# History of pooling group 3 through a buffer of its own, the samples' last states in one step, and decay broadcasts one step ahead

**Profile.** How to read it: one execution, slowest core, us unless ns; L and a number is a source line. 1 busy time by engine, 2 the same in 40 slices (tenths; PEclk the granted TensorE clock), 3 DMA queues, 4 the chain that set the end, 5 groups by cost and what they waited for, 6 DMA issues and landing times.

```text
span 2411.8 us, 38019 instructions; the slowest of 8 cores (2402.7 to 2411.8 us)
## 1 busy us (share of the span) xinstructions
PE 2249.0 (93%) x13170; PEld 1103.0 (46%) x13170; DVE 1076.8 (45%) x2060; ACT 958.9 (40%) x1729; POOL 645.1 (27%) x664
## 2 busy tenths in 40 slices
PE   6999999998999999999999988898986999999996
PEld 2444444444444444434555444454543555445553
DVE  2121477777722412145221467777776423422134
ACT  3110477888321311145110267777773311311124
POOL 2001145554210000022000127777662100000003
PEclk9999899999999999999999989999987999999998
DMA  9846323342676754667634716787768764443422
GB/s 153 110 64 77 88 27 43 38 51 38 79 90 121 105 71 65 88 138 153 125 52 63 130 54 135 146 162 143 152 157 155 104 117 70 71 70 53 71 45 79
DMA packets 246697, 226.42 MB, mean 94 GB/s; under 512 B 50832, under 2 KB 213104, under 8 KB 246384
## 3 DMA queue, kind: packets, MB, share of 16 engines
q0 software_dynamic: 207248, 139.78, 44.9%
q1 hardware_dynamic: 39264, 84.22, 11.3%
HBM read 323.58 MB, written 40.15 MB: 151 GB/s over the span
## 4 chain that ended last, share of the span: by engine, by line
PE 76%; DVE 8%; ACT 7%; issue 5%; DMA 1%; POOL 1%; SPq 0%; DVEq 0%; ACTq 0%; POOLq 0%
PE bank L363 76%; DVE sb_xn L1210 1%; DVE sb_arena L1396 1%; DVE sb_arena L1372 1%; ACT sb_arena L930 1%; DMA sb_arena<-xT 1%; DVE sb_arena L1210 1%; ACT sb_arena L985 1%; ACT sb_arena L884 1%; ACT sb_arena L807 1%; DVE sb_arena L1325 1%; ACT sb_arena L892 1%; ACT sb_arena L958 1%; DMA sb_arena<-pool 1%; POOL sb_arena L1720 1%
## 5 line engine op out<-in xcount | busy, mean ns | idle before, releaser
L363 PE MATMUL bank<-sb_xn,sb_wsl 128*128 128x512 bf16 (+1 forms) x5232 | 1035.4, 353 | 27.2 <-ACT sb_arena L1028 11.8
L363 PEld LDWEIGHTS bank<-sb_xn,sb_wsl 128*128 128x128 bf16 x5232 | 472.4, 99 | 531.7 <-issue 69.8
L363 PE MATMUL bank<-sb_arena 128*128 128x512 bf16 (+6 forms) x3432 | 527.2, 302 | 73.7 <-ACT sb_arena L985 23.0
L363 PE MATMUL bank<-sb_arena,sb_wsl 128*128 128x512 bf16 (+1 forms) x2096 | 406.0, 349 | 1.1 <-DVE sb_arena L1587 0.9
L363 PEld LDWEIGHTS bank<-sb_arena 128*128 128x128 bf16 (+2 forms) x3432 | 253.6, 100 | 317.3 <-issue 120.9
L1220 DVE TENSOR_TENSOR sb_arena<-bank,sb_arena 128x512 bf16<-128x512 f32 (+1 forms) x220 | 134.2, 611 | 479.7 <-PE bank L363 477.1
L828 ACT ACTIVATE sb_arena<-bank 128x512 f32<-128x512 f32 (+1 forms) x220 | 117.0, 533 | 505.5 <-PE bank L363 474.6
L363 PEld LDWEIGHTS bank<-sb_arena,sb_wsl 128*128 128x128 bf16 x2096 | 190.5, 99 | 200.6 <-issue 3.6
L363 PE MATMUL bank<-sb_xn,sb_arena 128*128 128x512 bf16 (+1 forms) x1168 | 225.9, 349 | 1.7 <-DVE sb_xn L1210 1.5
L807 ACT ACTIVATE sb_arena<-sb_arena 128x512 bf16<-128x512 f32 (+1 forms) x200 | 100.3, 556 | 287.3 <-DVE sb_arena L1232 220.3
L1232 DVE SCALAR_TENSOR_TENSOR sb_arena<-bank,sb_arena 128x512 f32<-128x512 f32 (+1 forms) x80 | 48.9, 611 | 244.8 <-PE bank L363 244.8
(11 more groups left out here) (152 smaller groups left out, 1937.4 us busy)
## 6 DMA issues: line engine op xcount, KB each, us to landing
sb_wsl<-w_gu POOLq DMA_DIRECT2D x25, 1024.0 KB, 17.5
sb_wsl<-w_in POOLq DMA_DIRECT2D x48, 512.0 KB, 12.2
sb_arena<-ssm SPq DMA_DIRECT2D x32, 512.0 KB, 6.8
o_ssm_s<-sb_arena SPq DMA_DIRECT2D x32, 512.0 KB, 7.2
sb_arena<-w_gu POOLq DMA_DIRECT2D x13, 1024.0 KB, 14.5
sb_wsl<-w_d POOLq DMA_DIRECT2D x9, 1024.0 KB, 11.6
sb_wsl<-w_in POOLq DMA_DIRECT2D x32, 256.0 KB, 12.7
hscr<-sb_arena SPq DMA_DIRECT2D x4, 2048.0 KB, 9.8
```

The lines of the kernel that those rows point to most:

```text
L363: return e.matmul(out, l, r, start=start, stop=stop)
```

**Timings so far.**

| what | before |
|---|---|
| median of 3 runs | 2413.38 us (2409.79 to 2702.61) |
| the profiled execution, its own time | 2413.32 us |
| its span on the slowest core | 2411.8 us (cores 2402.7 to 2411.8) |
| granted TensorE clock, by core | 0.970 to 0.976 |
| PE busy | 2249.0 us, 93% |
| VectorE / ScalarE / GpSimd busy | 45% / 40% / 27% |
| chain that ended last, by engine | PE 76%, DVE 8%, ACT 7%, issue 5%, DMA 1% |
| load of one block of four sample states on GpSimd's queue (1795 to 1846 us) | 5.3 us to landing |

**Computes.**

```python
def _layer(x, p, ssm0, conv0, pool0, pos0, ...):
    h = x + 0.5 * _swiglu(_rmsnorm(x, norm_ffn1), w_ffn1_gu, w_ffn1_down)
    u = _rmsnorm(h, norm_mix)
    z, xbc, dt_raw, v, gates = jnp.split(u @ w_in, cuts, axis=-1)
    ext = jnp.concatenate([conv0, xbc], axis=1)
    xbc = jax.nn.silu(conv_b + sum(ext[:, k:k + l] * conv_w[k] for k in range(CONV_W)))
    xs, Bm, Cm = jnp.split(xbc, ...)                     # 8 groups of 4 heads, state 128
    dt = jax.nn.softplus(dt_raw + dt_bias)
    y, h_last = _ssd(xs, dt, A, Bm, Cm, h0)              # chunks of 128, decay exp(a_cs[t] - a_cs[s])
    y = _rmsnorm((y + d_skip * xs) * jax.nn.silu(z), norm_ssd)   # per group
    a_branch = y @ w_ssd_out
    pooled, new_pool = _pool(v, pool0, pos0)             # mean over windows 2, 4, 8, 16, minus v
    b_branch = (per_group(pooled, w_pool_group) * pool_scale) @ w_pool_out
    h = h + (g0 * a_branch + g1 * b_branch) @ w_o        # g = sigmoid(gates)
    h = h + 0.5 * _swiglu(_rmsnorm(h, norm_ffn2), w_ffn2_gu, w_ffn2_down)
    h = h + jax.nn.sigmoid(_rmsnorm(h, norm_ple) @ w_ple_gate) * (p @ w_ple)
```

**Patch.** The history of pooling group 3 is loaded into `hist3`, in the room of a state buffer whose last store is done, and GpSimd copies it into `vb`. In step 16 the last samples' four blocks of states are all handled; before, two of them waited for step 17, and their group norm moves from step 18 to 17. The decay broadcasts of a unit (`decay`, on TensorE and VectorE) move from the step that uses them into the end of the step before; with them `decay_w` goes first on ScalarE, the group norm's sum goes ahead of projection 4 on TensorE, `y_add` follows `y_out` on VectorE, and the samples' `lbm` moves into the step before on GpSimd.

```diff
...
         VL = 1039 + 368
-        self.vb = [carve(A + 9216 + i * 12288, [2, VL]) for i in range(2)]; self.gs01 = carve(A, [2, NT]); self.pw = [carve(R, [2, VL + 1]), carve(R + 35328, [2, VL + 1])]
+        self.vb = [carve(A + 9216 + i * 12288, [2, VL]) for i in range(2)]; self.hist3 = carve(A + 9344, [2, 368]); self.gs01 = carve(A, [2, NT]); self.pw = [carve(R, [2, VL + 1]), carve(R + 35328, [2, VL + 1])]
         self.t16 = carve(BT + 12288, [32])
...
         for b in (0, 2):
-            pd = k.take(pe, ('dS', u, q, b), k.narrow if q % 2 or (un.g, q) == (7, 2) else k.dense)
+            pd = k.take(pe, ('dS', u, q, b), k.narrow if q % 2 else k.dense)
             for bb in range(2):
...
             if u1:
-                decay(u1, (0, 1))
-            if un:
-                proj(un, (0,))
-            if u1:
-                decay(u1, (2, 3))
                 decay_pair(u1, (0, 1))
             if un:
-                proj(un, (1,))
+                proj(un, (0, 1))
             if s0:
...
                 y_state(s1, 0)
-            if s2:
+            if s2 and i < 17:
                 y_state(s2, 2)
+            if u2:
+                group_norm(u2, k.narrow)
+            if s3 and i < 18:
+                group_norm(s3, k.narrow)
+            if i == 17 and sb.s:
+                group_norm(s2, (7,))
             if un:
                 proj(un, (4,))
-            if u2:
-                group_norm(u2, k.narrow)
-            if s3:
-                group_norm(s3, k.narrow if i < 18 else (7,))
+            if un and i:
+                decay(un, (0, 1))
             if un:
...
                 dt_turn(sb, sb.parts[0])
+            if un and i:
+                decay(un, (2, 3))
             if s1:
                 y_state(s1, 1)
-            if s2:
+            if s1 and i == 16:
+                y_state(s1, 2)
+                y_state(s1, 3)
+            if s2 and i < 17:
                 y_state(s2, 3)
             if un:
                 conv(un)
             if s0:
                 conv_s(s0)
+            if i == 0:
+                decay(un, (0, 1, 2, 3))
             if i == 16 and sb.first:
...
                 act.wait_ge(pool_done, ('vtail', s, gi))
+                if s and gi == 2:
+                    act.wait_ge(pool_done, 'hist3')
                 if gi < 2:
...
                 if np_ < n:
-                    act.wait_ge(k.pool0_in[gi % 2], ('pool0', gi))
+                    if gi == 3:
+                        act.wait_ge(pool_done, 'hist3')
+                    else:
+                        act.wait_ge(k.pool0_in[gi % 2], ('pool0', gi))
                     i = e.copy(vb[:, c, 1039:1407].rearrange("p (b t) -> p b t", t=23)[:, :, 15:23], p[:, np_:n].rearrange("p (b t) -> p b t", t=8))
...
             if u1:
+                decay_w(u1)
                 decay_e(u1)
...
                 to_tokens_s(s1)
-            if u1:
-                decay_w(u1)
-            if s1:
                 decay_w(s1)
...
                 dt_two(sb, sb.parts[2])
-            if s3:
+            if s3 and i < 18:
                 square(s3)
             if u1:
                 state_out(u1)
             if u2:
                 group_rs(u2)
-            if s3:
+            if s3 and i < 18:
                 group_rs(s3)
+            if i == 17 and sb.s:
+                square(s2)
+                group_rs(s2)
             if i == 18:
...
                 y_out(u2)
-            if u1:
-                decay(u1)
+                y_add(u2)
             if s1:
                 decay(s1)
             if i == 1:
                 dt_one(sb, sb.parts[1])
-            if u2:
-                y_add(u2)
             if u1:
...
                 sample_states(s1, 0)
-            if s2:
+            if s2 and i < 17:
                 sample_states(s2, 2)
             if i == 17 and sb.first:
                 pool_stage(sb, 3)
+            if un:
+                decay(un)
             if u2:
                 group_norm(u2)
-            if s3:
+            if s3 and i < 18:
                 group_norm(s3)
             if s1:
                 sample_states(s1, 1)
+            if s1 and i == 16:
+                sample_states(s1, 2)
+                sample_states(s1, 3)
+            if s2 and i < 17:
+                sample_states(s2, 3)
             if s2:
-                sample_states(s2, 3)
                 y_out_s(s2)
+            if i == 17 and sb.s:
+                group_norm(s2)
 
...
                 e.tensor_copy(k.tail16[:, 7, :, :], k.pre16[:, :, 512:515]).then_inc(pool_done.up(('tailsave', (0, 7, 1))), 1)
-            if s1:
-                lbm(s1)
             if un and un.p == 0 and i:
...
                 sample_states(s1, 0)
-            if s2:
+            if s2 and i < 17:
                 mask_b(s2, 2)
...
                 sample_states(s1, 1)
-            if s2:
+            if s2 and i < 17:
                 mask_b(s2, 3)
                 sample_states(s2, 3)
             if s1:
                 load_s16(4 * s1.g + 2)
                 load_s16(4 * s1.g + 3)
+            if s1 and i == 16:
+                mask_b(s1, 2)
+                sample_states(s1, 2)
+                mask_b(s1, 3)
+                sample_states(s1, 3)
             if s2 and s2.g < 7:
                 load_s16(4 * s2.g + 4)
                 load_s16(4 * s2.g + 5)
+            if s0:
+                lbm(s0)
             if un and un.p == 0 and un.g:
...
                 pool.wait_ge(k.pool_out, ('pool', gi + 2))
+            if gi == 3:
+                pool.wait_ge(k.hist3_in, 'hist3')
+                e.tensor_copy(vb[:, :, 1039:1407], k.hist3[:, :, :]).then_inc(pool_done.up('hist3'), 1)
             e.tensor_copy(vb[:, :, 0:15], k.ptail[:, 2 * gi:2 * gi + 2, :]).then_inc(pool_done.up(('vtail', s, gi)), 1)
...
                     conv_load(g + 1)
+                else:
+                    sp.wait_ge(k.s0_out[0], ('s0', 27))
+                    e.dma_start(out=k.hist3[:, :, :], in_=k.pool0[:, 6:8, :]).then_inc(k.hist3_in.up('hist3'), 16)
                 for kk in range(4 * g, 4 * g + 4):
...
                     sp.wait_ge(dve_done, ('pooled', s, 2 * gi + 5))
-                else:
+                elif gi == 2:
                     pool_room(k, sp, gi)
-                e.dma_start(out=k.vb[gi % 2][:, :, 1039:1407], in_=k.pool0[:, 2 * gi:2 * gi + 2, :]).then_inc(k.pool0_in[gi % 2].up(('pool0', gi)), 16)
+                if gi < 3:
+                    e.dma_start(out=k.vb[gi % 2][:, :, 1039:1407], in_=k.pool0[:, 2 * gi:2 * gi + 2, :]).then_inc(k.pool0_in[gi % 2].up(('pool0', gi)), 16)
                 if gi in (2, 1, 0):
...
```

More of the change, by code:

```diff
@@ L331, in __init__ @@
         self.pool0_in = [count("pool0_in%d" % i, 16) for i in range(2)]
+        self.hist3_in = count("hist3_in", 16)
         self.pool_out = count("pool_out", 16)
```

**Forecast.** TensorE was taken to bound the kernel, with its idle time in the two mixers and at their end to win: 12 + 5 + 12 + 10 = 39 us, less 4 for VectorE, 35 us, so 2378 us, 80% between 2360 and 2398.

**Effect.** Change in run time: -0.23%.

The change makes the kernel 0.23% faster: 2404.6 us (median of 8 runs) against 2412.7 us of the runs beside it, ratio 0.9977 with a 95% interval of 0.9967 to 0.9987. The profiled execution's slowest core has a span of 2403.9 us against 2411.8 us before.

The account below looks back on a forecast made before the run.

Parts of the forecast that it names:

- 12 us in block 0: Block 0, TensorE: group norm's sum ahead of projection 4 brings gate activations earlier; 12 us of 16.2 us waits come back.
- 5 in block 1: Block 1, TensorE: the same earlier sum wins back 5 us of the 6.8 us of waits for gate activations.
- 12 in block 1: Block 1: earlier decay exponentials on ScalarE and earlier adds win 10 us at projections' copies and 2 at L1286.
- 10 at the end: Kernel's end: 11.8 us history wait goes, a GpSimd copy comes; earlier last states and their late load cancel; 10 us won.
- 4 off for VectorE: Deduction of 4 us from the 39 us gain: VectorE does decay adds behind its states while TensorE's bank ring comes round.
- 10 were counted: Block 1: of 18.1 us of TensorE waits for ScalarE's copies of the projections, 10 us come back.
- 2 were to come back: Block 1: of 5.9 us of TensorE waits at L1286, VectorE's first output operation, 2 us come back.
- GpSimd's copy of the history: At the end: a GpSimd copy, estimated at 1.5 us, replaces the 11.8 us wait for the pooling history.
- The way to the other side that was named: Decay adds wait for GpSimd's 4.05 us masks; some 30 steps lose 1.5 us each, about 2450 us; slower by over 2%: 0.04.

**Why the prediction was wrong.**

The prediction was 2378 us (2360 to 2398) from these terms: 12 us in block 0 and 5 in block 1 from the group norm's sum ahead of projection 4 on TensorE; 12 in block 1 from ScalarE and the adds being earlier; 10 at the end from the pooling history; 4 off for VectorE. Measured were 2404.6 us, a ratio of 0.9977 (0.9967 to 0.9987).

**The main cause: a collision of VectorE with GpSimd that the new order made.** Six times in block 1 the samples' add on VectorE (128x256 fp32, both operands in SBUF) now meets GpSimd's build of the diagonal convolution matrices, and takes 3.42 us where it took 0.42. The group norm ahead of it meets the samples' mask on GpSimd and loses 1.0 us. TensorE waits 4.25 us for the bank behind them and then runs 16 matmuls at a granted clock of 0.58, in 6.04 us for 3.62. Two steps of block 1 went from a mean of 51.4 to 54.4 us. With the samples' output moved ahead of the group norm on VectorE, and nothing else, both operations were short, two steps took 48.0 us and the kernel 2363.1 us: the two collisions cost the change 41.5 us. With the diagonal matrices a quarter of their size (1.04 us) and VectorE's order untouched the add took 0.85 us and the kernel 2385.1 us, so 19.5 us are shown for the add's length alone; with both edits it took 2364.0 us, so nothing of that comes on top. That the other 22 us are the norm's hold and the rest of the add's, with the low clock behind both, follows from the waits (4.25, 1.7 and 0.28 us in the three kernels); the mask was not moved by itself.

**The step that failed** is "I take 4 off for VectorE, which does the decay adds behind its states while TensorE's ring of banks comes round to them". It is the term of the sum that was mis-sized: with the collision in it, it measures 41.5 us. It counted the work on VectorE and the banks, and not which GpSimd operation runs at the moment to which the work behind the adds is moved. The trace of before had rows that lead there: the add ended at 1586.17, the GpSimd operation of 3.6 us began at 1588.84, and the change puts 2.7 us of decay adds ahead of that add. That alone would have brought its end to about 1588.9, where GpSimd only begins; the mask, which the change moved as well, holds the norm up by 1.0 us and so pushes the add into the diagonal matrices (in the changed kernel it begins at 1684.51, 0.47 us after they begin). That chain is read from the rows and was not tried by itself. The sign of such a hold also stood in the trace of before, where the norm's median is 0.74 us and its longest instruction 2.42 (shortest, median and longest in ns):

```profile
L1325 DVE SCALAR_TENSOR_TENSOR sb_arena<-sb_arena,sb_vec x80: 339/743/2418, 334.7 to 1833.3; 128x512 bf16<-128x512 f32 x64, 128x128 bf16<-128x128 f32 x16
```

Without the collision the change takes the kernel to a ratio of 0.9801, more than was forecast.

The Trainium skill, page "SBUF — State Buffer", section "Who interferes with whom", says that a VectorE instruction with two inputs in SBUF contends with a GpSimd instruction that reads SBUF, that what they contend for is an exclusive lock, and that a VectorE instruction with at most one SBUF input outside the two-port modes does not contend. The traces agree: the add ends 0.28 us after GpSimd's operation of 3.61 us, and the VectorE operations with an operand in a bank ran beside the same operation at their usual lengths (1.41 us for two).

**Block 0: the gain came, from another part of the change.** Forecast were 12 us from the sum ahead of projection 4; block 0 became 19.3 us shorter. But with that order alone in the kernel before, the step stayed at 19.57 us and the block won 2.6 us, since TensorE then waited 14.7 us in all for the squares ahead of the sum. With the order undone in the changed kernel the step was about 18.5 us, against 18.19 with it, and the block 4.1 us longer. So some 15 of the 19.3 us come from the earlier decays, with the earlier adds and squares behind them, which the prediction had counted at nothing in block 0. That the term was of the right order was luck.

**Block 1: right on TensorE's waits for ScalarE.** The waits for the gate activations, 6.8 us, are gone from the list, and of those for the projections' copies, 18.1 us, one wait of 5.5 us at the start of the block is left: 12.6 us back, where 10 were counted. Of the 5.9 us of waits for the first operation of VectorE's output, 2 were to come back; with the collision out of the way they are 5.9 again, so none did. The sum ahead of projection 4, counted at 5 us, was worth some 15 us of block 1 in the kernel before and 4.3 in the changed kernel. What the collision left visible of all this was a block 1 of 632.0 us against 619.4.

**The end: 10 us forecast.** In the kernel before, the history buffer alone cut the wait from 11.8 to 3.1 us and the kernel by 7 us (0.9971). In the changed kernel the wait is under 1 us, but other waits of the last steps grew: 5.6 us for the samples' squares against 2.1 before, 2.7 us for the late load of states against none, 4.3 us for VectorE's adds into the states against 2.2. From the transposes of the last full step (1776.09 us before, 1775.06 after) to the load of h it took 180.5 us against 185.4, and 176.2 with the history buffer alone. That the single step for the last states costs the difference is the reading of these waits and was not tried by itself. GpSimd's copy of the history, put at 1.5 us without a row for it, took 0.81.

**The way to the other side that was named did not occur.** It was a wait of VectorE's decay adds for GpSimd's masks, which was to cost 1.5 us in each of some 30 steps and give about 2450 us (30 times 1.5 on 2413 make 2458; 2450 holds with the 10 us of the end kept). Of the 29.7 us that VectorE is idle ahead of these adds in the changed kernel, 23.6 are for TensorE, in 18 places, and 6.1 for GpSimd, in one, for a copy and not for the masks. GpSimd hurt in the steps through SBUF, not through a semaphore.

**What to carry to other kernels.**

Before work is moved on VectorE, lay GpSimd's timeline beside it, and ask which operations with two operands in SBUF come to lie over a GpSimd operation, the longest one first. An operation that takes several times its usual length at the same shape is the sign; the engine counts as busy then, so no list of waits names GpSimd. If a reorder wins in one block and loses in another that has more work on GpSimd, moving a short operation out from beside the long one may be all that is missing: here one call moved in VectorE's program was worth 41.5 us.
